# Retention's q and k turned by VectorE and GpSimd instead of TensorE, with the score products later in the pair

## The chip, the cores and the metric

One core of a Trainium2 chip runs the whole program. The metric is the device time of one execution in microseconds; three runs of the kernel before stand below. TensorE, VectorE, ScalarE, GpSimd and SyncE are PE, DVE, ACT, POOL and SP in the rows; PEld is the weight load of TensorE.

## The reference, cut to what matters

One decoder layer over 256 tokens of width 2048: a norm, one wide input projection, three groups of heads (retention 4, gated DeltaNet 6, block attention 6; 128 columns a head), gates, and one output projection. The change touches retention alone, in chunks of 128 tokens:

```python
def retention(q, k, v):
    ...
    scores = jnp.einsum('bhncd,bhnsd->bhncs', q, k) * decay_mat[None, :, None]
    intra = jnp.einsum('bhncs,bhnse->bhnce', scores, v)
    k_w = k * jnp.exp((c - 1 - pos) * log_gamma)[None, :, None, :, None]
    kv = jnp.einsum('bhncd,bhnce->nbhde', k_w, v)
    ...
    cross = jnp.einsum('bhncd,nbhde->bhnce', q_w, s_prev)
    return (intra + cross).reshape(b, h, s, d).astype(in_dtype)
...
y = jnp.concatenate([y_ret, y_gdn, y_moba], axis=-1)
return x + jnp.einsum('bte,ed->btd', y, w_out).astype(x.dtype)
```

The score product contracts over the 128 features of a head, so q and k, which the projection leaves with tokens on the partitions, have to be turned to features on the partitions first.

## The kernel before, in words

TensorE's stream is the two projections, cut into numbered **units** of work: 64 units for each head and for each 512 output columns. From the retention heads on, two units are three matmuls of 512 columns (a float32 weight is split into a high part `w_hi` and a low part `w_lo`; lines 1482, 1484 and 1485). Eight units use one weight tile. For each tile SyncE loads `w_raw` (eight buffers), ScalarE copies the high part (`high_part`, line 454), VectorE subtracts it to get the low part (`low_part`, line 356), and TensorE waits for the low part at the tile's first unit. There are four buffers of split tiles, and both halves are made three tiles ahead: in the programs of ScalarE and VectorE the high part of tile n stands at unit 8(n-3), and the low part at unit 8(n-3)+4. ScalarE's waits until TensorE is done with tile n-4.

The heads' own work stands between these units at places written out by hand. `advance(u)` issues the split work of all units below u, then the next step of the heads is issued; `stream(u)` does the same on TensorE. Each engine runs its list in order, so a step that waits holds up all that stands behind it. Heads go in pairs: three pairs of gated DeltaNet (p = 0 to 2), two of retention (p = 3 and 4), three of block attention. The steps of pair p lie while the units of the next pair stream: its base is unit 128(p+1), that is 512 and 640 for the two retention pairs.

`mix_ret` is the retention pair. TensorE turns q and k by eight transposes into two PSUM banks (at base+6), ScalarE and VectorE copy these to `qT` and `kT`, and then come the four score products ("gram", base+14), two state products ("s1", base+20) and the six output products ("o", base+28). Then follow the head norm, `turn_rows` (a VectorE transpose that turns 32x32 blocks within each group of 32 partitions), and GpSimd's `move_blocks`, 16 copies of 32 partitions by 128 elements that put the blocks in their place. ScalarE and VectorE then split the result into `yT` (`split_rows`). All three engines do this for the output of every retention and block attention pair. `mT` holds the turned blocks; its first eight rows are `turned` and `spread`.

Around pair 3, GpSimd first does `split_y` for the last DeltaNet pair (line 829), after VectorE's `gated_pair` (line 1264) and ScalarE's copy. The gate of a pair is one VectorE instruction (line 1069).

Of the kernel before, what the change touches and what calls it, by code (L numbers as in the profile page):

```python
# [22 lines left out]
ACT = mybir.ActivationFunctionType  # L23
# [78 lines left out]
U_CHAIN = [U_Y[5] + 7 + 34 * _j for _j in range(GDN // 2)]  # L102
TAP_AT = {116: (1, 0), 124: (1, 1), 130: (1, 2), 142: (1, 3), 198: (2, 0), 200: (2, 1), 208: (2, 2), 220: (2, 3),
          222: (3, 0), 236: (3, 1), U_Y[2] + 7: (4, 0), U_Y[2] + 13: (4, 1), U_CHAIN[0] + 2: (5, 0), U_CHAIN[0] + 6: (5, 1)}
U_RET = {"tr": 6, "gram": 14, "s1": 20, "o": 28, "out": 52}
U_MOBA = {"qtr": 5, "ktr": 26, "score": 34, "pt": 54, "o": 62, "out": 72}


# [27 lines left out]
def layer(nc, x, norm_w, w_in, conv_w, a_log, dt_bias, ret_norm_w, gdn_norm_w, q_norm_w, k_norm_w, w_out,  # L136
          table, out):
    ctx = ExitStack()
    with ctx:
# [5 lines left out]
        def S(name):  # L145
            if name not in sems:
                sems[name] = ctx.enter_context(nc.semaphore(name))
            return sems[name]
# [124 lines left out]
        FIRST_ROWS = GDN // 2  # L273
        turned = mT[:, 0:4, :]
        spread = mT[:, 4:8, :]
        kT = kq[:, 0].rearrange("p c k t -> p (c k t)")
        qT = kq[:, 1].rearrange("p c k t -> p (c k t)")

        def tile_at(n):

# [163 lines left out]
        def _(act):  # L444
# [288 lines left out]
            def mix_ret(p, j, base):  # L733
                U = {k: base + v for k, v in U_RET.items()}
                advance(base + 1)
                act.wait_ge(S("ev_done"), TOK_EV + in_rows(p))
                for h in range(2):
                    act.activation(ktok[:, h, :], rows[h][:, 0, 1, :], ACT.Copy,
                                   scale=cst[:, K_KDEC + 2 * j + h:K_KDEC + 2 * j + h + 1]).then_inc(S("r_ktok"), 1)
                advance(U["tr"] + 2)  # L740
                act.wait_ge(S("r_tr"), j + 1)
                act.activation(qT, mx[0][:, :], ACT.Copy).then_inc(S("r_qT"), 1)
                gate_tanh(p)
                advance(U["s1"] + 1)
                act.wait_ge(S("r_s1_psum"), j + 1)
                act.activation(st[:, :, :], mx[3][:, 0:2 * P].rearrange("p (h c) -> p h c", h=2), ACT.Copy).then_inc(S("r_st"), 1)
                advance(U["o"] + 2)
                act.wait_ge(S("o_psum"), p + 1)
                act.activation(os_[:, :, :, :], mx[2][:, :].rearrange("p (h c e) -> p h c e", h=2, c=C), ACT.Copy).then_inc(S("os"), 1)
                squares(p)  # L750
                advance(U["out"] + 20)
                split_rows(p, Y_BLOCK["ret"] + 2 * j, [sm[:, 96 + 2 * j + h:97 + 2 * j + h] for h in range(2)])
# [56 lines left out]
        def _(pool):  # L809
# [61 lines left out]
            def move_blocks(dst, src, done):  # L871

                for d in range(4):
                    if d:
                        pool.wait_ge(S("moved"), moved[0])
                    for q in range(4):
                        a, i = q * QUART, (q ^ d) * QUART
                        ins = pool.tensor_copy(dst[i:i + QUART, :, a:a + QUART], src[a:a + QUART, :, i:i + QUART])  # L878
                        if d < 3:
                            ins.then_inc(S("moved"), 1)  # L880
                            moved[0] += 1
                        else:
                            ins.then_inc(S(done), 1)

            def rms_power(p):
                pool.wait_ge(S("o_ms"), p + 1)
# [17 lines left out]
            for p, (kind, j) in enumerate(PAIRS):  # L904
                if kind == "gdn":
                    if p:
                        split_y(p - 1, Y_BLOCK["gdn"] + 2 * (p - 1))
                    rms_power(p)
                    if p + 1 == GDN // 2:
                        split_y(p, Y_BLOCK["gdn"] + 2 * p)  # L910
                elif kind == "ret":
                    rms_power(p)
                    spread_rows(p)
                else:
                    mix_moba(p, j, 128 * (p + 1))
                    spread_rows(p)
# [3 lines left out]
        def _(dve):  # L920
# [347 lines left out]
            def turn_rows(p):  # L1268
# [2 lines left out]
                    dve.wait_ge(S("otr"), FIRST_ROWS + 4 * (p - FIRST_ROWS))  # L1271
                dve.transpose(turned.rearrange("p n c -> p (n c)"), on[:, :, :, :].rearrange("p h c e -> p (h c e)")).then_inc(S("y_turned"), 1)  # L1272

            def split_rows(p, y0, scales):

                dve.wait_ge(S("yt_hi"), 2 * (p + 1) - GDN)
                if len(scales) == 1:
                    dve.scalar_tensor_tensor(yT[:, y0:y0 + 2, 1, :], spread.rearrange("p (h c) t -> p h (c t)", h=2), scales[0],
                                             yT[:, y0:y0 + 2, 0, :].bitcast(F32), ALU.mult, ALU.subtract).then_inc(S("yt_lo"), 1)
                else:  # L1280
                    for h in range(2):
                        ins = dve.scalar_tensor_tensor(yT[:, y0 + h, 1, :], spread[:, 2 * h:2 * h + 2, :].rearrange("p c t -> p (c t)"), scales[h],
                                                       yT[:, y0 + h, 0, :].bitcast(F32), ALU.mult, ALU.subtract)
                    ins.then_inc(S("yt_lo"), 1)

            def mix_ret(p, j, base):
                U = {k: base + v for k, v in U_RET.items()}
                advance(U["tr"] + 2)
                dve.wait_ge(S("r_tr"), j + 1)
                dve.tensor_copy(kT, mx[1][:, :]).then_inc(S("r_kT"), 1)  # L1290
                advance(U["gram"] + 2)
                dve.wait_ge(S("r_gram"), j + 1)
                for h in range(2):
                    dec = cst[:, K_DECAY + (2 * j + h) * P:K_DECAY + (2 * j + h + 1) * P].unsqueeze(1).broadcast_to([P, C, P])
                    dve.tensor_tensor(aT[:, 2 * h:2 * h + 2, :], mx[2][:, h * T:(h + 1) * T].rearrange("p (c t) -> p c t", c=C), dec,
                                      ALU.mult).then_inc(S("r_at"), 1)
                gate(p)
                advance(U["o"] + 2)
                dve.wait_ge(S("os"), p + 1)
                for h in range(2):  # L1300
                    ins = dve.scalar_tensor_tensor(os_[:, h, 1, :], mx[3][:, (2 + h) * P:(3 + h) * P],
                                                   cst[:, K_QDEC + 2 * j + h:K_QDEC + 2 * j + h + 1],
                                                   os_[:, h, 1, :], ALU.mult, ALU.add)
                ins.then_inc(S("os_full"), 1)
                mean_square(p, False)
                advance(U["o"] + 18)
                norm_out(p, False)
                turn_rows(p)
                advance(U["out"] + 22)
                split_rows(p, Y_BLOCK["ret"] + 2 * j, [sm[:, 96 + 2 * j + h:97 + 2 * j + h] for h in range(2)])  # L1310
# [106 lines left out]
            for p, (kind, j) in enumerate(PAIRS):  # L1417
                if kind == "gdn":
                    chain(p)
                else:  # L1420
                    if PAIRS[p - 1][0] == "gdn":
                        norm_out(p - 1, True)
                        advance(U_CHAIN[p - 1] + 38)
                        gated_pair(p - 1, mx[2], [sm[:, 96 + RET:97 + RET]] * 2)
                    {"ret": mix_ret, "moba": mix_moba}[kind](p, j, 128 * (p + 1))
            advance(64 * GROUPS)
            residual(6)
# [10 lines left out]
        def _(pe):  # L1438
# [313 lines left out]
            def mix_ret(p, j, base):  # L1752
                U = {k: base + v for k, v in U_RET.items()}
                after_gdn = PAIRS[p - 1][0] == "gdn"
                stream(U["tr"])
                pe.wait_ge(S("ev_done"), TOK_EV + in_rows(p))
                if after_gdn:
                    pe.wait_ge(S("yf_done"), p)
                for i, bank in ((1, mx[1]), (0, mx[0])):
                    for n in range(4):  # L1760
                        ins = pe.transpose(bank[:, n * P:(n + 1) * P], rows[n // 2][:, n % 2, i, :], ident)
                ins.then_inc(S("r_tr"), 1)
                stream(U["gram"])
                pe.wait_ge(S("r_qT"), j + 1)
                pe.wait_ge(S("r_kT"), j + 1)
                for n in range(4):
                    ins = pe.matmul(mx[2][:, n * P:(n + 1) * P], feat(kT, n // 2, n % 2), feat(qT, n // 2, n % 2), start=True, stop=True)
                ins.then_inc(S("r_gram"), 1)
                stream(U["s1"])
                if not after_gdn:  # L1770
                    pe.wait_ge(S("yt_lo"), p - GDN // 2)
                pe.wait_ge(S("r_ktok"), 2 * j + 2)
                for h in range(2):
                    ins = pe.matmul(mx[3][:, h * P:(h + 1) * P], ktok[:, h, :], rows[h][:, 0, 2, :], start=True, stop=True)
                ins.then_inc(S("r_s1_psum"), 1)
                stream(U["o"])
                pe.wait_ge(S("r_st"), j + 1)
                for h in range(2):
# [80 lines left out]
```

## Time and profile before

| | us |
|---|---|
| median of three runs (lowest, highest) | 519.87 (519.46, 519.91) |
| span of the profiled execution, first to last instruction | 516.6 |
| what lies around that span, by the median of the runs | 3.3 |
| TensorE busy in the span | 510.8 |
| VectorE busy | 340.7 |
| ScalarE busy | 276.8 |
| GpSimd busy | 129.5 |

TensorE's records overlap, since each matmul starts before the one ahead of it has ended, so its cost in the stream is read from one start to the next and not from the duration of a record. The granted clock is 0.999 of full speed over the span. GpSimd's spans include the time in which a started instruction can't get on. The profiled execution's time outside its span isn't listed by itself; the median of the runs stands for it.

### The profile page before, as it was taken

To read this page: it belongs to the slowest core of one execution; us is meant where nothing else is said; L and a number is where in the kernel's file an instruction comes from. 1 tells how busy PE (TensorE), PEld (TensorE's weight loads), DVE (VectorE), ACT (ScalarE), POOL (GpSimd) and SP (SyncE) were. 2 spreads that over 40 slices of the span, in tenths; PEclk is the share of its full clock that TensorE was granted. 3 is DMA by queue.
4 is the path that set the end of the run, shared out by engine and by line. 5 is a ranking of instruction groups with operands and counts; after the bars stand their busy time and mean duration, and the time that the engine had idled before them with its cause. 6 is when DMAs were issued, how large, how long until landed. Compare 5 with 4: busy or idle time off the path is not lost.

```text
span 516.6 us, 8874 instructions
## 1 busy us (share of the span) xinstructions
PE 510.8 (99%) x3476; PEld 428.9 (83%) x3476; DVE 340.7 (66%) x534; ACT 276.8 (54%) x439; POOL 129.5 (25%) x164
## 2 busy tenths in 40 slices
PE   8999999999999999999999999999999999999996
PEld 6888888888888888888888888888888888888885
DVE  3999999989775867565554555655457555646551
ACT  4776645654247766564545554664556456343340
POOL 5764253315231312110510050105010510230000
PEclk9999999999999999999999999999999999999999
DMA  8999655665845465575677477667765557767711
GB/s 280 312 290 237 176 128 158 180 156 149 214 114 136 124 157 144 149 185 157 174 189 191 124 204 204 166 160 199 185 188 160 169 160 225 213 189 224 250 41 42
DMA packets 146924, 91.69 MB, mean 177 GB/s; under 512 B 7907, under 2 KB 135874, under 8 KB 146882
## 3 DMA queue, kind: packets, MB, share of 16 engines
q1 hardware_dynamic: 143392, 88.94, 62.6%
q10 hardware_dynamic: 3490, 2.18, 1.5%
q8 instruction: 27, 0.44, 0.4%
q14 instruction: 15, 0.12, 0.1%
HBM read 89.00 MB, written 2.10 MB: 176 GB/s over the span
## 4 chain that ended last, share of the span: by engine, by line
PE 95%; DVE 2%; DMA 1%; SPq 1%; ACT 0%; issue 0%; DVEq 0%
PE pj L1482 20%; PE pj L1485 20%; PE pj L1484 20%; PE pj L1460 13%; PE pj L1461 6%; PE pj L1530 2%; DMA w_raw<-in_w_in_dram 1%; PE pj L1539 1%; PE mx L1628 1%; PE pj L1457 1%; DVE w_lo L356 1%; PE mx L1679 1%; PE mx L1661 1%; PE mx L1737 1%; PE mx L1806 1%; PE mx L1636 0%
## 5 line engine op out<-in xcount | busy, mean ns | idle before, releaser
L356 DVE TENSOR_TENSOR w_lo<-w_raw,w_hi 128x1024 fp32r<-128x1024 f32 x160 | 199.9, 1257 | 86.2 <-ACT w_hi L454 85.8
L454 ACT ACTIVATE w_hi<-w_raw 128x1024 fp32r<-128x1024 f32 x159 | 167.5, 1057 | 127.3 <-PE pj L1485 105.1
L1482 PE MATMUL pj<-w_hi,hT 128*128 128x512 f32 x320 | 127.0, 397 | 0.0
L1484 PE MATMUL pj<-w_hi,hT 128*128 128x512 f32 x320 | 125.9, 393 | 0.0
L1485 PE MATMUL pj<-w_lo,hT 128*128 128x512 f32 x320 | 124.9, 390 | 0.0
L1460 PE MATMUL pj<-hT,w_hi 128*128 128x512 f32 x300 | 109.3, 404 | 0.2 <-DVE w_lo L356 0.2
L1461 PE MATMUL pj<-hT,w_lo 128*128 128x256 f32 x300 | 83.9, 280 | 0.0
L1485 PEld LDWEIGHTS pj<-w_lo,hT 128*128 128x128 f32 x320 | 60.1, 188 | 12.4
L1482 PEld LDWEIGHTS pj<-w_hi,hT 128*128 128x128 f32 x320 | 60.1, 188 | 11.9
L1484 PEld LDWEIGHTS pj<-w_hi,hT 128*128 128x128 f32 x320 | 60.2, 188 | 11.5
L1460 PEld LDWEIGHTS pj<-hT,w_hi 128*128 128x128 f32 x300 | 56.3, 188 | 14.2 <-DVE w_lo L356 1.4
L878 POOL COPY mT<-mT 32x128 f32<-32x128 f32 x80 | 38.1, 476 | 77.0 <-DVE mT L1272 72.6
L1461 PEld LDWEIGHTS pj<-hT,w_lo 128*128 128x128 f32 x300 | 56.6, 189 | 0.6
L812 POOL TENSOR_TENSOR sm<-sm,cst 128x8 f32<-128x8 f32 (+2 forms) x12 | 18.1, 1504 | 144.3 <-DVE sm L1320 53.4
L1482 PE MATMUL pj<-w_hi,yT 128*128 128x512 f32 x128 | 50.8, 397 | 0.0
L1485 PE MATMUL pj<-w_lo,yT 128*128 128x512 f32 x128 | 50.2, 392 | 0.0
L1484 PE MATMUL pj<-w_hi,yT 128*128 128x512 f32 x128 | 49.9, 390 | 0.0
L849 POOL TENSOR_TENSOR ev<-ev 128x256 f32<-128x256 f32 x22 | 24.7, 1123 | 75.6 <-ACT ev L469 75.6
L998 DVE SCALAR_TENSOR_TENSOR big<-raw,pcol,big 128x256 f32<-128x256 f32 x54 | 32.8, 610 | 1.3
L1485 PEld LDWEIGHTS pj<-w_lo,yT 128*128 128x128 f32 x128 | 24.0, 188 | 5.5
L1484 PEld LDWEIGHTS pj<-w_hi,yT 128*128 128x128 f32 x128 | 24.0, 188 | 5.2
L1482 PEld LDWEIGHTS pj<-w_hi,yT 128*128 128x128 f32 x128 | 24.1, 188 | 4.8
(243 smaller groups left out, 518.7 us busy)
## 6 DMA issues: line engine op xcount, KB each, us to landing
w_raw<-in_w_in_dram SPq DMA_DIRECT2D x256, 256.0 KB, 3.4
w_raw<-in_w_out_dram SPq DMA_DIRECT2D x64, 256.0 KB, 3.9
big<-in_x_dram SPq DMA_DIRECT2D x9, 256.0 KB, 5.2
out_dram<-sq ACTq DMA_DIRECT2D x7, 256.0 KB, 5.8
big<-in_x_dram SPq DMA_DIRECT2D x3, 512.0 KB, 7.6
cst<-table_dram SPq DMA_DIRECT2D x1, 682.0 KB, 9.6
big<-in_x_dram SPq DMA_DIRECT2D x2, 128.0 KB, 2.7
out_dram<-sq ACTq DMA_DIRECT2D x1, 128.0 KB, 2.7
```

What stands on the lines that cost most here:

```text
L356: eng.tensor_tensor(w_lo[:, n % NSPLIT, :], w_raw[:, n % NRAW, :], w_hi[:, n % NSPLIT, :].bitcast(F32), ALU.subtract).then_inc(S("lo"), 1)
L454: act.activation(w_hi[:, n % NSPLIT, :], w_raw[:, n % NRAW, :], ACT.Copy).then_inc(S("hi_done"), 1)
L812: return pool.tensor_tensor(sm[:, dst:dst + n], sm[:, src:src + n], cst[:, K_POW:K_POW + n], ALU.pow)
L849: pool.tensor_tensor(ev[:, n % 2, 0:T], ev[:, n % 2, 0:T], ev[:, n % 2, T:2 * T], ALU.add).then_inc(S("halves"), 1)
L878: ins = pool.tensor_copy(dst[i:i + QUART, :, a:a + QUART], src[a:a + QUART, :, i:i + QUART])
L998: ins = dve.scalar_tensor_tensor(dst, raw_of(j, h, i, slice(k, k + T)), tap, dst, ALU.mult, ALU.add)
L1460: pe.matmul(pj[s][:, :], high, hT[:, kc].rearrange("p a t -> p (a t)"), start=first, stop=False)
L1461: ins = pe.matmul(pj[s][:, 0:T], low, hT[:, kc, 0, :], start=False, stop=False)
L1482: ins = pe.matmul(bank[:, :], src[:, kc, 0, tok], hi[:, k, :], start=first, stop=False)
L1484: pe.matmul(bank[:, :], src[:, kc, 1, tok], hi[:, k, :], start=False, stop=False)
L1485: ins = pe.matmul(bank[:, :], src[:, kc, 0, tok], lo[:, k, :], start=False, stop=last)
L1530: pe.matmul(pj[s][:, :], block_of(hi, 0, s, k), hT[:, TK * t + k].rearrange("p a t -> p (a t)"), start=t == 0 and k == 0, stop=False)
```

## The change

The eight transposes of a retention pair, the two PSUM banks that they filled and the two copies out of them are gone. In their place VectorE turns q and k of one head (both chunks, 512 elements a partition) in 32x32 blocks into four free rows of `mT` (`turn_qk`), and GpSimd copies the blocks into `kq`, where the products read them (`spread_qk`, 16 copies a head through `move_blocks`). The four rows serve both heads, so head 1 is turned only when head 0 is copied. The state products move ahead of the score products; the score products go from base+14 to base+44, the output products from base+28 to base+58, and the split of the output by 30 units as well. `qT` and `kT` change places in `kq`.

```diff
--- before.py
+++ after.py
@@ -102,7 +102,7 @@
 U_CHAIN = [U_Y[5] + 7 + 34 * _j for _j in range(GDN // 2)]
 TAP_AT = {116: (1, 0), 124: (1, 1), 130: (1, 2), 142: (1, 3), 198: (2, 0), 200: (2, 1), 208: (2, 2), 220: (2, 3),
           222: (3, 0), 236: (3, 1), U_Y[2] + 7: (4, 0), U_Y[2] + 13: (4, 1), U_CHAIN[0] + 2: (5, 0), U_CHAIN[0] + 6: (5, 1)}
-U_RET = {"tr": 6, "gram": 14, "s1": 20, "o": 28, "out": 52}
+U_RET = {"gate": 8, "s1": 20, "gram": 44, "o": 58, "out": 82}
 U_MOBA = {"qtr": 5, "ktr": 26, "score": 34, "pt": 54, "o": 62, "out": 72}
 
 
@@ -273,8 +273,18 @@
         FIRST_ROWS = GDN // 2
         turned = mT[:, 0:4, :]
         spread = mT[:, 4:8, :]
-        kT = kq[:, 0].rearrange("p c k t -> p (c k t)")
-        qT = kq[:, 1].rearrange("p c k t -> p (c k t)")
+        qT = kq[:, 0].rearrange("p c k t -> p (c k t)")
+        kT = kq[:, 1].rearrange("p c k t -> p (c k t)")
+        turned_qk = mT[:, 8:12, :]
+
+        def head_qk(h):
+
+            return kq[:, :].rearrange("p s c k t -> p s (c k t)")[:, :, 2 * h * P:2 * (h + 1) * P].rearrange("p s (c t) -> p c s t", c=C)
+
+        def qk_sets(j, h):
+
+            return 4 * (2 * j + h + 1)
+
 
         def tile_at(n):
 
@@ -737,9 +747,7 @@
                 for h in range(2):
                     act.activation(ktok[:, h, :], rows[h][:, 0, 1, :], ACT.Copy,
                                    scale=cst[:, K_KDEC + 2 * j + h:K_KDEC + 2 * j + h + 1]).then_inc(S("r_ktok"), 1)
-                advance(U["tr"] + 2)
-                act.wait_ge(S("r_tr"), j + 1)
-                act.activation(qT, mx[0][:, :], ACT.Copy).then_inc(S("r_qT"), 1)
+                advance(U["gate"])
                 gate_tanh(p)
                 advance(U["s1"] + 1)
                 act.wait_ge(S("r_s1_psum"), j + 1)
@@ -875,12 +883,23 @@
                         pool.wait_ge(S("moved"), moved[0])
                     for q in range(4):
                         a, i = q * QUART, (q ^ d) * QUART
-                        ins = pool.tensor_copy(dst[i:i + QUART, :, a:a + QUART], src[a:a + QUART, :, i:i + QUART])
+                        ins = pool.tensor_copy(dst[i:i + QUART, ..., a:a + QUART], src[a:a + QUART, ..., i:i + QUART])
                         if d < 3:
                             ins.then_inc(S("moved"), 1)
                             moved[0] += 1
                         else:
                             ins.then_inc(S(done), 1)
+
+            def spread_qk(p, j, h):
+
+                pool.wait_ge(S("r_turned"), 2 * j + h + 1)
+                pool.wait_ge(S("o_psum"), p)
+                if j:
+                    pool.wait_ge(S("otr"), FIRST_ROWS + 4 * (p - FIRST_ROWS))
+                else:
+                    pool.wait_ge(S("y_lo"), GDN // 2)
+                move_blocks(head_qk(h), turned_qk.rearrange("p (c s) e -> p c s e", c=C), "r_qk")
+                pool.wait_ge(S("r_qk"), qk_sets(j, h))
 
             def rms_power(p):
                 pool.wait_ge(S("o_ms"), p + 1)
@@ -909,6 +928,8 @@
                     if p + 1 == GDN // 2:
                         split_y(p, Y_BLOCK["gdn"] + 2 * p)
                 elif kind == "ret":
+                    for h in range(2):
+                        spread_qk(p, j, h)
                     rms_power(p)
                     spread_rows(p)
                 else:
@@ -1271,6 +1292,14 @@
                     dve.wait_ge(S("otr"), FIRST_ROWS + 4 * (p - FIRST_ROWS))
                 dve.transpose(turned.rearrange("p n c -> p (n c)"), on[:, :, :, :].rearrange("p h c e -> p (h c e)")).then_inc(S("y_turned"), 1)
 
+            def turn_qk(p, j, h):
+
+                dve.wait_ge(S("ev_done"), TOK_EV + in_rows(p) - 2 + 2 * h)
+                if 2 * j + h:
+                    dve.wait_ge(S("r_qk"), qk_sets(j, h) - 4)
+                dve.transpose(turned_qk.rearrange("p (c s) e -> p c (s e)", c=C),
+                              rows[h][:, :, 0:2, :].rearrange("p c s e -> p c (s e)")).then_inc(S("r_turned"), 1)
+
             def split_rows(p, y0, scales):
 
                 dve.wait_ge(S("yt_hi"), 2 * (p + 1) - GDN)
@@ -1285,16 +1314,16 @@
 
             def mix_ret(p, j, base):
                 U = {k: base + v for k, v in U_RET.items()}
-                advance(U["tr"] + 2)
-                dve.wait_ge(S("r_tr"), j + 1)
-                dve.tensor_copy(kT, mx[1][:, :]).then_inc(S("r_kT"), 1)
+                advance(base + 1)
+                turn_qk(p, j, 1)
+                advance(U["gate"] + 4)
+                gate(p)
                 advance(U["gram"] + 2)
                 dve.wait_ge(S("r_gram"), j + 1)
                 for h in range(2):
                     dec = cst[:, K_DECAY + (2 * j + h) * P:K_DECAY + (2 * j + h + 1) * P].unsqueeze(1).broadcast_to([P, C, P])
                     dve.tensor_tensor(aT[:, 2 * h:2 * h + 2, :], mx[2][:, h * T:(h + 1) * T].rearrange("p (c t) -> p c t", c=C), dec,
                                       ALU.mult).then_inc(S("r_at"), 1)
-                gate(p)
                 advance(U["o"] + 2)
                 dve.wait_ge(S("os"), p + 1)
                 for h in range(2):
@@ -1422,6 +1451,8 @@
                         norm_out(p - 1, True)
                         advance(U_CHAIN[p - 1] + 38)
                         gated_pair(p - 1, mx[2], [sm[:, 96 + RET:97 + RET]] * 2)
+                    if kind == "ret":
+                        turn_qk(p, j, 0)
                     {"ret": mix_ret, "moba": mix_moba}[kind](p, j, 128 * (p + 1))
             advance(64 * GROUPS)
             residual(6)
@@ -1752,27 +1783,21 @@
             def mix_ret(p, j, base):
                 U = {k: base + v for k, v in U_RET.items()}
                 after_gdn = PAIRS[p - 1][0] == "gdn"
-                stream(U["tr"])
+                stream(U["s1"])
                 pe.wait_ge(S("ev_done"), TOK_EV + in_rows(p))
                 if after_gdn:
                     pe.wait_ge(S("yf_done"), p)
-                for i, bank in ((1, mx[1]), (0, mx[0])):
-                    for n in range(4):
-                        ins = pe.transpose(bank[:, n * P:(n + 1) * P], rows[n // 2][:, n % 2, i, :], ident)
-                ins.then_inc(S("r_tr"), 1)
+                else:
+                    pe.wait_ge(S("yt_lo"), p - GDN // 2)
+                pe.wait_ge(S("r_ktok"), 2 * j + 2)
+                for h in range(2):
+                    ins = pe.matmul(mx[3][:, h * P:(h + 1) * P], ktok[:, h, :], rows[h][:, 0, 2, :], start=True, stop=True)
+                ins.then_inc(S("r_s1_psum"), 1)
                 stream(U["gram"])
-                pe.wait_ge(S("r_qT"), j + 1)
-                pe.wait_ge(S("r_kT"), j + 1)
+                pe.wait_ge(S("r_qk"), qk_sets(j, 1))
                 for n in range(4):
                     ins = pe.matmul(mx[2][:, n * P:(n + 1) * P], feat(kT, n // 2, n % 2), feat(qT, n // 2, n % 2), start=True, stop=True)
                 ins.then_inc(S("r_gram"), 1)
-                stream(U["s1"])
-                if not after_gdn:
-                    pe.wait_ge(S("yt_lo"), p - GDN // 2)
-                pe.wait_ge(S("r_ktok"), 2 * j + 2)
-                for h in range(2):
-                    ins = pe.matmul(mx[3][:, h * P:(h + 1) * P], ktok[:, h, :], rows[h][:, 0, 2, :], start=True, stop=True)
-                ins.then_inc(S("r_s1_psum"), 1)
                 stream(U["o"])
                 pe.wait_ge(S("r_st"), j + 1)
                 for h in range(2):
```

On VectorE, the rows of the program around pair 3 before, from the last DeltaNet pair's gated product (`yf`) to the output products' state part (`os`); L356 is the low part of a tile, L1290 the copy of `kT`, L1295 the decayed scores, L1069 the gate:

```order
L1264 SCALAR_TENSOR_TENSOR yf<-mx,sm,big 128x256 x2
L356 TENSOR_TENSOR w_lo<-w_raw,w_hi 128x1024 x3
L1290 COPY kq<-mx 128x512
L356 TENSOR_TENSOR w_lo<-w_raw,w_hi 128x1024
L1295 TENSOR_TENSOR aT<-mx,cst 128x256 x2
L1069 SCALAR_TENSOR_TENSOR big<-big,raw 128x512
L356 TENSOR_TENSOR w_lo<-w_raw,w_hi 128x1024 x2
L1301 SCALAR_TENSOR_TENSOR os<-mx,cst,os 128x128 x2
```

And the same place of the changed kernel, where L366 is the low part, L1300 the new transpose, L1090 the gate and L1325 the decayed scores:

```order
L1285 SCALAR_TENSOR_TENSOR yf<-mx,sm,big 128x256 x2
L1300 STREAM_TRANSPOSE mT<-raw 128x512
L366 TENSOR_TENSOR w_lo<-w_raw,w_hi 128x1024 x2
L1300 STREAM_TRANSPOSE mT<-raw 128x512
L366 TENSOR_TENSOR w_lo<-w_raw,w_hi 128x1024
L1090 SCALAR_TENSOR_TENSOR big<-big,raw 128x512
L366 TENSOR_TENSOR w_lo<-w_raw,w_hi 128x1024 x5
L1325 TENSOR_TENSOR aT<-mx,cst 128x256 x2
```

The second transpose stands ahead of the low part of tile 67 and of the gate, and five low parts (tiles 68 to 72) stand between the gate and the scores, where one stood between the copy of `kT` and the scores.

On GpSimd, from the last `split_y` (`yT`) on, before; L812 is a small power on `sm`, L878 the block copies of `move_blocks`:

```order
L829 TENSOR_TENSOR yT<-yf,yT 128x2x256
L812 TENSOR_TENSOR sm<-sm,cst 128x4
L878 COPY mT<-mT 32x4x32 x16
L812 TENSOR_TENSOR sm<-sm,cst 128x4
L878 COPY mT<-mT 32x4x32 x16
```

And in the changed kernel, where L837, L820 and L886 are the same lines:

```order
L837 TENSOR_TENSOR yT<-yf,yT 128x2x256
L886 COPY kq<-mT 32x2x2x32 x32
L820 TENSOR_TENSOR sm<-sm,cst 128x4
L886 COPY mT<-mT 32x4x32 x16
L886 COPY kq<-mT 32x2x2x32 x32
L820 TENSOR_TENSOR sm<-sm,cst 128x4
L886 COPY mT<-mT 32x4x32 x16
```

Each pair has 32 more copies, 16 a head, ahead of its power; those of the second pair stand behind the 16 copies of the first pair's output.

## Rows read from the trace of the kernel before

**Rows 1.** The page: busy time, shares of the chain, the high part's group

```profile
PE 510.8 (99%) x3476; PEld 428.9 (83%) x3476; DVE 340.7 (66%) x534; ACT 276.8 (54%) x439; POOL 129.5 (25%) x164
...
PE 95%; DVE 2%; DMA 1%; SPq 1%; ACT 0%; issue 0%; DVEq 0%
...
L454 ACT ACTIVATE w_hi<-w_raw 128x1024 fp32r<-128x1024 f32 x159 | 167.5, 1057 | 127.3 <-PE pj L1485 105.1
```

**Rows 2.** TensorE's waits, longest first: us in total, times, longest

```profile
PE pj L1547 <- POOL er L814: 1.3, 1, 1.3
...
```

**Rows 3.** Timeline of TensorE, pair 3 and pair 4's start: start, us, operation

```profile
232.00 0.39 PE L1485 MATMUL pj<-w_lo,hT 128*128 128x512 f32 x1
232.23 1.03 PE L1761 MATMUL mx<-cst,raw 128*128 128x128 f32 x8
...
233.33 0.40 PE L1484 MATMUL pj<-w_hi,hT 128*128 128x512 f32 x1
...
235.61 0.39 PE L1485 MATMUL pj<-w_lo,hT 128*128 128x512 f32 x1
...
236.96 0.40 PE L1484 MATMUL pj<-w_hi,hT 128*128 128x512 f32 x1
...
238.59 0.40 PE L1485 MATMUL pj<-w_lo,hT 128*128 128x512 f32 x1
...
239.49 0.39 PE L1484 MATMUL pj<-w_hi,hT 128*128 128x512 f32 x1
...
242.03 0.60 PE L1779 MATMUL mx<-st,kq 128*128 128x128 f32 x4
...
279.44 1.04 PE L1761 MATMUL mx<-cst,raw 128*128 128x128 f32 x8
```

**Rows 4.** Timeline of GpSimd: split_y, two sets of copies, single copies

```profile
227.44 1.55 POOL L829 TENSOR_TENSOR yT<-yf,yT 128x512 fp32r<-128x512 f32 x1 [5.08 <-ACT yT L595]
...
251.91 8.35 POOL L878 COPY mT<-mT 32x128 f32<-32x128 f32 x16 [4.08 <-DVE mT L1272]
...
448.02 9.53 POOL L878 COPY mT<-mT 32x128 f32<-32x128 f32 x16 [21.55 <-DVE mT L1272]
...
251.91 1.19 POOL L878 COPY mT<-mT 32x128 f32<-32x128 f32 x1 [4.08 <-DVE mT L1272]
253.16 0.29 POOL L878 COPY mT<-mT 32x128 f32<-32x128 f32 x1
253.51 0.29 POOL L878 COPY mT<-mT 32x128 f32<-32x128 f32 x1
...
254.55 1.17 POOL L878 COPY mT<-mT 32x128 f32<-32x128 f32 x1
...
257.51 1.37 POOL L878 COPY mT<-mT 32x128 f32<-32x128 f32 x1
```

**Rows 5.** Low parts (line 356) within two sets of copies: window, busy (count)

```profile
251.91:260.26 8.35, 3.58 (x3) 1.00 0.74 192
...
448.02:457.55 9.53, 4.82 (x4) 1.00 0.73 224
```

**Rows 6.** Timeline of VectorE around pair 3

```profile
225.82 0.87 DVE L1264 SCALAR_TENSOR_TENSOR yf<-mx,sm,big 128x256 f32<-128x256 f32 x2 [0.81 <-PE mx L1749]
226.62 1.21 DVE L356 TENSOR_TENSOR w_lo<-w_raw,w_hi 128x1024 fp32r<-128x1024 f32 x1
228.81 1.26 DVE L356 TENSOR_TENSOR w_lo<-w_raw,w_hi 128x1024 fp32r<-128x1024 f32 x1 [0.98 <-ACT w_hi L454]
...
237.60 0.68 DVE L1069 SCALAR_TENSOR_TENSOR big<-big,raw 128x512 f32<-128x512 f32 x1
...
251.14 0.71 DVE L1272 STREAM_TRANSPOSE mT<-on 128x512 f32<-128x512 f32 x1
...
254.27 1.31 DVE L356 TENSOR_TENSOR w_lo<-w_raw,w_hi 128x1024 fp32r<-128x1024 f32 x1 [1.31 <-ACT w_hi L454]
...
261.24 0.88 DVE L1282 SCALAR_TENSOR_TENSOR yT<-mT,sm,yT 128x256 fp32r<-128x256 f32 x2 [2.51 <-ACT yT L731]
```

More of the change, by code:

```diff
@@ L1758, in mix_ret @@
                     pe.wait_ge(S("yf_done"), p)
-                for i, bank in ((1, mx[1]), (0, mx[0])):
-                    for n in range(4):
-                        ins = pe.transpose(bank[:, n * P:(n + 1) * P], rows[n // 2][:, n % 2, i, :], ident)
-                ins.then_inc(S("r_tr"), 1)
-                stream(U["gram"])
-                pe.wait_ge(S("r_qT"), j + 1)
-                pe.wait_ge(S("r_kT"), j + 1)
-                for n in range(4):
-                    ins = pe.matmul(mx[2][:, n * P:(n + 1) * P], feat(kT, n // 2, n % 2), feat(qT, n // 2, n % 2), start=True, stop=True)
-                ins.then_inc(S("r_gram"), 1)
-                stream(U["s1"])
-                if not after_gdn:
+                else:
                     pe.wait_ge(S("yt_lo"), p - GDN // 2)
@@ L1775, in mix_ret @@
                 ins.then_inc(S("r_s1_psum"), 1)
+                stream(U["gram"])
+                pe.wait_ge(S("r_qk"), qk_sets(j, 1))
+                for n in range(4):
+                    ins = pe.matmul(mx[2][:, n * P:(n + 1) * P], feat(kT, n // 2, n % 2), feat(qT, n // 2, n % 2), start=True, stop=True)
+                ins.then_inc(S("r_gram"), 1)
                 stream(U["o"])
```

## The prediction

> **What bounds the kernel now.** I read the page first. TensorE is busy 99% of the span and is 95% of the chain that ended last [rows 1]. The list of its waits begins with 1.3 us, at the program's start, and falls from there [rows 2]. So in the stage of the retention pairs TensorE waits for nothing: whatever leaves its stream is gained in full, and whatever makes it wait is paid in full. Other engines count only where they would make it wait.
>
> The timeline of TensorE prices the stream [rows 3]. The start at 232.00 is the last matmul before the eight transposes of pair 3, and 233.33 is the second one behind them. From 233.33 to 235.61 there are ten matmuls, so 0.228 us from start to start. A unit is a matmul and a half, 0.342 us, and a tile of eight units is 2.73 us.
>
> **What leaves TensorE.** From 232.00 to 233.33 is 1.33 us for two matmuls (0.455 us) and the transposes: **0.875 us a pair, 1.75 us in all**. The same reading gives 0.90 us for the score products (235.61 to 236.96) and 0.445 us for the state products (238.59 to 239.49) [rows 3]. These two move and cost the same elsewhere.
>
> The two copies out of PSUM leave ScalarE and VectorE, which TensorE doesn't wait for, so they give nothing here.
>
> **What is added.** VectorE turns 512 elements a partition twice a pair. The transpose it does today on as many takes 0.71 us, and GpSimd starts 0.06 us after its end (251.14 to 251.91) [rows 4, 6]. The price of the new one lies between nothing and a multiple of this; I take 0.71, since element count and blocks are the same.
>
> GpSimd copies 16 blocks a head. Undisturbed, copies start 0.346 us apart (253.16, 253.51) [rows 4], so a set of 16 is 5.54 us. The new copies have one more dimension (32x2x2x32). Bounds: 0.29 us each, a copy's own record, and 1.16 us each, what `split_y` needs for its whole 512 elements once it gets on (below) [rows 4]. I take 0.346, since elements, partitions and runs of 32 are alike.
>
> But sets take 8.35 and 9.53 us, not 5.54 [rows 4]. The long copies explain it: those at 251.91, 254.55 and 257.51 took 1.19, 1.17 and 1.37 us in place of 0.29. VectorE's low part of 254.27 ends at 255.58, and the copy that began at 254.55 ends at 255.72, just behind it [rows 4, 6]. Three low parts lie in the first set and four in the second [rows 5]. **A low part holds the copies up by about 0.95 us** (0.90, 0.88 and 1.08 over 0.29); 5.54 + 3 x 0.95 = 8.39 and 5.54 + 4 x 0.95 = 9.34 come near both sets.
>
> The Trainium skill, "SBUF — State Buffer", section "Who interferes with whom", has a rule that speaks against the change: a VectorE instruction with two SBUF inputs and a GpSimd instruction that reads SBUF exclude each other, and whichever starts second waits for the whole of the first. The trace agrees in kind. Taken at its word a low part would cost its whole 1.23 us and the sum below would be an estimated 528; the rows say 0.95, and I go by them.
>
> The gate (line 1069, 0.68 us [rows 6]) reads two SBUF tiles like the low part. Here it costs the copies between nothing and 0.68; I take 0.5, the low part's proportion.
>
> **Pair 3.** When must the score products be served? TensorE reaches unit 518 at 232.23, now without the transposes. Fourteen units to the state products at unit 532: 237.01. Plus 0.445 and 24 units to unit 556: **due at 245.65**.
>
> When are they served?
>
> - VectorE ends the gated product at 226.69 [rows 6], turns head 0 (to 227.4), then makes the low part of tile 65 (226.62 before), to about 228.55.
> - `split_y` on GpSimd starts at 227.44 [rows 4]. Before, it ended at 228.99, 1.16 us after the low part that began at 226.62 and ended at 227.83. So now it ends at 229.7, and the low part of tile 66 runs behind it.
> - Set for head 0: 5.54 + 0.95 to 236.2. Meanwhile VectorE stands at the second transpose. Behind it queue the low parts of tiles 67 on and the gate. TensorE needs tile 67 at unit 536, 238.8; it is ready at 238.1. This stall is covered by 0.7 us.
> - Turning head 1 and the hand-over, 0.77: 237.0.
> - Set for head 1: while it runs VectorE catches up on tiles 67 to 71, and tile 72 becomes possible too (ScalarE's high part of 1.06 us [rows 1] starts at unit 552, 244.3, so the low part starts at 245.4, before the set ends). 5.54 + 6 x 0.95 + 0.5 = 11.75: **248.75**.
>
> So TensorE waits 3.1 us at the score products. The weight loads on SP wait for low parts eight tiles back; a delay of some 5 us there meets about 15 us until the tile is used, so it costs nothing.
>
> **Pair 4.** From 248.75: 0.90 and 14 units to the output products at 254.45. Before, these started at 242.03 and the split of the output ended at 262.12, 20.09 later [rows 3, 6]. Its 16 copies now meet four low parts instead of three, as the split at unit 614 comes with the tiles in another place: 275.5. Head 0 is turned behind that (276.25). Its set meets tiles 80 to 82: 5.54 + 2.85, to 284.65. Turn and hand-over: 285.4. Head 1's set again meets six low parts and the gate: 297.15. Due: pair 4 began 47.21 behind pair 3 (279.44, 232.23) [rows 3], less its transposes 46.34, so 295.1. **TensorE waits 2.1 us.** The low part of tile 83, queued behind the second transpose, is ready at 286.7, and TensorE needs it at unit 664, some 288.
>
> The later output phase adds to ScalarE: two evacuations of the next head now stand right behind its squares. The low part of tile 75 then comes some 3 us ahead of its use, so this costs nothing; without the cover it would be the 1.4 us of these evacuations. Block attention shifts as a whole.
>
> **Sum.** -1.75 + 3.1 + 2.1 = +3.45. On the profile's span, 516.6 + 3.45 = 520.05; 3.3 us lie around it. Against the median of the runs, 519.87, this is **523.3 us**.
>
> **Rivals.**
>
> *The blocks are there in time* (faster). For: both sets and the turn need 5.54 + 0.77 + 5.54 = 11.85 us undisturbed, and pair 3 has 245.65 - 229.7 = 15.95. Then only the transposes' saving is left: 519.87 - 1.75 = 518.1. It decides by the hold: seven low parts and the gate must cost under 4.1 us, that is about 0.55 us a low part. Against: three copies that each lost 0.88 us or more, and VectorE must do the low parts in that time, since TensorE eats a tile every 2.73 us.
>
> *Only pair 3 is exposed.* Pair 4 starts its turning after its own predecessor's output, and my chain to there is the longest. If it is 2 us shorter, or the set meets two low parts fewer, pair 4 waits for nothing: -1.75 + 3.1, 521.2.
>
> *Dearer copies.* The fourth dimension costs 0.05 us a copy, 0.8 a set, 1.6 a pair: 523.3 + 3.2 = 526.5. No row shows such a copy, neither for nor against.
>
> **Chances.** Forecast 0.53, in time 0.20, only pair 3 0.12, dearer copies 0.15. Range 520.3 to 527.0: it leaves out the case of the blocks in time, 0.20; its low end is pair 3 alone with a hold of 0.84 us, its upper end the dearer copies. The forecast's own range, by holds of 0.85 to 1.05 us carried through both pairs, is 521.4 to 525.0. A measurement of this kernel can tell about 0.2%, 1 us, from no change. Faster by more: 0.20. Within: 0.08, the low side of pair 3 alone. Slower: 0.72.
>
> **What the profile after would show.** The eight transposes gone; TensorE's list of waits led by the first score product, some 3 us at pair 3 and 2 at pair 4, released by GpSimd's last copy. Sets for head 1 of about 11 to 12 us with copies of over 1 us, against 6 to 7 for head 0 of pair 3, where VectorE stands waiting. VectorE's wait at the second transpose 6 us long. I am wrong if single copies aren't near 0.29 us, if low parts stop delaying them, or if TensorE waits for a low part at tile 67 or 83 rather than at the scores.

## The result and the profile after

The changed kernel took 522.74 us (median of five runs, 521.67 to 523.67), against 519.57 us before (five runs, 519.08 to 519.91). The ratio is 1.006, with a 95% interval of 1.0049 to 1.0071: 3.2 us slower. The profiled execution has a span of 521.1 us, 4.5 us longer than that of [rows 1]; it took 522.91 us. What lies around the span is 1.8 us in all five runs. In the runs of the kernel before whose spans are listed it is about 2.1 us, and not the 3.3 us of the table above, which sets the span of one execution against the median of others. So the profiled execution of before took an estimated 516.6 + 2.1 = 518.7 us, 1.2 us under its median, and the 4.5 us overstate what the change costs.

The page after, first the busy times, then the shares of the chain that ended last:

```profile
PE 511.4 (98%) x3460; PEld 428.8 (82%) x3460; DVE 342.3 (66%) x536; ACT 275.4 (53%) x437; POOL 167.3 (32%) x228
...
PE 42%; POOL 2%; issue 0%; DVE 0%; DVEq 0%
```

GpSimd is busy 38 us longer than in [rows 1]; its 64 new copies take 33.2 us of that. GpSimd is now in the chain; in [rows 1] it wasn't. The chain after is followed back only to the copies of pair 4 (285.10 us), so its shares can't be set against those before. TensorE's 16 transposes are gone from the count (3460 for 3476).

The list of TensorE's waits (us in total, times, longest) answers to [rows 2]. Its new head is the score products, released by GpSimd's copies:

```profile
PE mx L1799 <- POOL kq L886: 3.6, 2, 2.3
PE pj L1578 <- POOL er L822: 1.3, 1, 1.3
...
```

TensorE's timeline shows both places; it answers to [rows 3]. At pair 3:

```profile
245.91 0.39 PE L1516 MATMUL pj<-w_lo,hT 128*128 128x512 f32 x1
248.61 1.89 PE L1799 MATMUL mx<-kq 128*128 128x128 f32 x8 [2.31 <-POOL kq L886]
250.15 0.77 PE L1513 MATMUL pj<-w_hi,hT 128*128 128x512 f32 x1
250.72 0.63 PE L1515 MATMUL pj<-w_hi,hT 128*128 128x512 f32 x1
251.15 0.63 PE L1516 MATMUL pj<-w_lo,hT 128*128 128x512 f32 x1
...
252.36 0.39 PE L1516 MATMUL pj<-w_lo,hT 128*128 128x512 f32 x1
```

And at pair 4:

```profile
296.38 0.39 PE L1516 MATMUL pj<-w_lo,hT 128*128 128x512 f32 x1
298.03 1.16 PE L1799 MATMUL mx<-kq 128*128 128x128 f32 x8 [1.26 <-POOL kq L886]
298.94 0.48 PE L1513 MATMUL pj<-w_hi,hT 128*128 128x512 f32 x1
299.25 0.40 PE L1515 MATMUL pj<-w_hi,hT 128*128 128x512 f32 x1
```

From start to start the stream loses 2.70 - 0.23 = 2.47 us at pair 3 and 1.65 - 0.23 = 1.42 at pair 4. But pair 3 loses more: behind the wait matmuls of 512 columns start 0.43 us apart (250.72, 251.15) instead of 0.23. The granted clock says why. The stretches after (span; busy time of TensorE, of its weight load, VectorE, ScalarE and GpSimd; then the granted clock as a share of 2.4 GHz, the share of the transfers, and GB/s):

```profile
248.00:249.00 1.00, 0.39 (x2) 0.39 (x3) 0.00 (x0) 0.00 (x0) 0.49 (x2) 0.92 1.07 245
249.00:252.00 3.00, 3.00 (x12) 2.62 (x11) 0.76 (x2) 0.00 (x0) 0.00 (x0) 0.50 0.64 176
252.00:253.00 1.00, 1.00 (x5) 0.87 (x4) 0.00 (x0) 0.16 (x1) 0.00 (x0) 0.88 0.00 0
```

TensorE had idled at the wait; then it ran some 3 us at 1.2 GHz. At pair 4, after the shorter wait, it didn't (1.00 from 298 to 301).

GpSimd's timeline answers to [rows 4]. The five longer records are `split_y`, head 0 and head 1 of pair 3, and head 0 and head 1 of pair 4:

```profile
227.96 2.14 POOL L837 TENSOR_TENSOR yT<-yf,yT 128x512 fp32r<-128x512 f32 x1 [5.08 <-ACT yT L605]
230.27 6.25 POOL L886 COPY kq<-mT 32x128 f32<-32x128 f32 x16 [0.17 <-POOL yT L837]
237.46 11.09 POOL L886 COPY kq<-mT 32x128 f32<-32x128 f32 x16 [0.94 <-POOL kq L886]
...
277.63 8.16 POOL L886 COPY kq<-mT 32x128 f32<-32x128 f32 x16 [2.54 <-DVE mT L1300]
286.73 11.24 POOL L886 COPY kq<-mT 32x128 f32<-32x128 f32 x16 [0.94 <-POOL kq L886]
...
231.74 0.29 POOL L886 COPY kq<-mT 32x128 f32<-32x128 f32 x1
...
237.46 1.14 POOL L886 COPY kq<-mT 32x128 f32<-32x128 f32 x1 [0.94 <-POOL kq L886]
238.66 0.64 POOL L886 COPY kq<-mT 32x128 f32<-32x128 f32 x1
239.35 1.17 POOL L886 COPY kq<-mT 32x128 f32<-32x128 f32 x1
240.58 1.17 POOL L886 COPY kq<-mT 32x128 f32<-32x128 f32 x1
241.82 1.17 POOL L886 COPY kq<-mT 32x128 f32<-32x128 f32 x1
```

VectorE's timeline through head 1's set, answering to [rows 6]:

```profile
236.63 0.71 DVE L1300 STREAM_TRANSPOSE mT<-raw 128x512 f32<-128x512 f32 x1 [5.44 <-POOL kq L886]
237.27 1.18 DVE L366 TENSOR_TENSOR w_lo<-w_raw,w_hi 128x1024 fp32r<-128x1024 f32 x1
238.37 0.78 DVE L1090 SCALAR_TENSOR_TENSOR big<-big,raw 128x512 f32<-128x512 f32 x1
239.07 3.77 DVE L366 TENSOR_TENSOR w_lo<-w_raw,w_hi 128x1024 fp32r<-128x1024 f32 x3
243.41 1.34 DVE L366 TENSOR_TENSOR w_lo<-w_raw,w_hi 128x1024 fp32r<-128x1024 f32 x1 [0.57 <-ACT w_hi L464]
246.13 1.24 DVE L366 TENSOR_TENSOR w_lo<-w_raw,w_hi 128x1024 fp32r<-128x1024 f32 x1 [1.38 <-ACT w_hi L464]
```

VectorE stands 5.44 us, then does six low parts and the gate while the set runs. An undisturbed copy takes 0.29 us as before; one that meets a low part takes 1.14 or 1.17, one that meets the gate 0.64. While three low parts run one behind the other (from 239.07, 3.77 us), one copy gets through beside each (239.35, 240.58, 241.82).

### The profile page after: what moved, and what is told of

Read it like the earlier page. It is cut to its first block and busy times, and to the rows that moved or that the text cites. A ratio compares the mean times of both kernels' runs of the same rounds, so it can differ in the third digit from the quotient of the medians.

```text
span 521.1 us, 8915 instructions
## 1 busy us (share of the span) xinstructions
PE 511.4 (98%) x3460; PEld 428.8 (82%) x3460; DVE 342.3 (66%) x536; ACT 275.4 (53%) x437; POOL 167.3 (32%) x228
## 5 line engine op out<-in xcount | busy, mean ns | idle before, releaser
L366 DVE TENSOR_TENSOR w_lo<-w_raw,w_hi 128x1024 fp32r<-128x1024 f32 x160 | 200.6, 1264 | 68.9 <-ACT w_hi L464 68.7
L886 POOL COPY mT<-mT 32x128 f32<-32x128 f32 x80 | 40.1, 501 | 74.9 <-DVE mT L1293 70.5
L820 POOL TENSOR_TENSOR sm<-sm,cst 128x8 f32<-128x8 f32 (+2 forms) x12 | 19.7, 1643 | 104.6 <-DVE sm L1349 42.3
L886 POOL COPY kq<-mT 32x128 f32<-32x128 f32 x64 | 33.2, 519 | 8.1 <-DVE mT L1300 2.5
L1515 PEld LDWEIGHTS pj<-w_hi,yT 128*128 128x128 f32 x128 | 24.0, 188 | 5.2
```

The source lines that it names most:

```text
L366: eng.tensor_tensor(w_lo[:, n % NSPLIT, :], w_raw[:, n % NRAW, :], w_hi[:, n % NSPLIT, :].bitcast(F32), ALU.subtract).then_inc(S("lo"), 1)
L820: return pool.tensor_tensor(sm[:, dst:dst + n], sm[:, src:src + n], cst[:, K_POW:K_POW + n], ALU.pow)
L886: ins = pool.tensor_copy(dst[i:i + QUART, ..., a:a + QUART], src[a:a + QUART, ..., i:i + QUART])
L1515: pe.matmul(bank[:, :], src[:, kc, 1, tok], hi[:, k, :], start=False, stop=False)
```

## The experiments

With the profile after in hand, two theories stood against each other. Mine: TensorE waits for the blocks, which VectorE's instructions with two SBUF inputs hold up, and pays again in clock. The rivals: the output phase 30 units later costs the time, or VectorE's stand at the second transpose does, or its load as such.

**Only the places moved.** The kernel before with its transposes, and the steps where the change has them (the gate's place on VectorE too):

```diff
-U_RET = {"tr": 6, "gram": 14, "s1": 20, "o": 28, "out": 52}
+U_RET = {"tr": 6, "s1": 20, "gram": 44, "o": 58, "out": 82}
```

> The kernel before with its transposes left on TensorE, and only the places moved as in the change: state products, then score products at unit 44, output products at 58, split at 82. Blocks theory (TensorE waits at the score products for GpSimd's copies, which VectorE's low parts hold up, and runs at the lower clock after the longer wait): no blocks here, so TensorE waits for nothing and the time is that of before, 519.6 us within 0.5. Rival, the shift of the output phase by 30 units costs (evacuations behind the squares, the split near the pair's end): slower than before by 2 to 5 us, 522 to 524.5, since this kernel keeps the shift and lacks the saving.

519.78 us, against 519.66 for before on the same chip; ratio 1.0 (0.999 to 1.0009). TensorE waits for nothing in these stages. The later phase costs nothing that shows (at most 0.5 us by the interval), so what the change costs has to come with the blocks.

**Score products later.** The changed kernel with them at 48, and then at 53 with the output products moved by one unit:

```diff
-U_RET = {"gate": 8, "s1": 20, "gram": 44, "o": 58, "out": 82}
+U_RET = {"gate": 8, "s1": 20, "gram": 48, "o": 58, "out": 82}
```

> The changed kernel with the score products at unit 48 instead of 44. Blocks theory: they are due 1.37 us later while the copies end at the same time, so the wait of 2.3 us at pair 3 becomes about 1, that of 1.3 us at pair 4 goes, and the clock holds as after pair 4's wait: before - 1.75 + 1.0 = 518.8. Rival, the shift of the output phase: it stays where it is, so the time stays at that of the change, 522.7.

518.89 us, 0.9988 (0.9977 to 0.9998). One wait is left, 0.9 us at pair 3, and none at pair 4:

```profile
PE mx L1799 <- POOL kq L886: 0.9, 1, 0.9
```

```diff
-U_RET = {"gate": 8, "s1": 20, "gram": 44, "o": 58, "out": 82}
+U_RET = {"gate": 8, "s1": 20, "gram": 53, "o": 59, "out": 83}
```

> The changed kernel with the score products at unit 53, output products at 59 and split at 83. Blocks theory: due 3.07 us later than at 44, more than either wait, so both waits go and what is left is the transposes' saving: before - 1.75 = 517.8, 0.9966 of before. Rival, the shift of the output phase: a unit later still, so 522.7 or more.

517.45 us, 0.996 (0.9947 to 0.9974). Its list of waits has no score product any more, while head 1's set is as long as at 44:

```profile
PE pj L1578 <- POOL er L822: 1.3, 1, 1.3
PE mx L1710 <- issue: 0.8, 1, 0.8
PE pj L1561 <- DVE hT L977: 0.4, 1, 0.4
```

```profile
237.92 11.09 POOL L886 COPY kq<-mT 32x128 f32<-32x128 f32 x16 [0.94 <-POOL kq L886]
```

So the copies needn't be faster, only awaited later. This version beats both kernels: 2.2 us under before, with the 1.75 us of the transposes well inside the interval (1.4 to 2.8 us). By the spans alone it is 1.9 us (medians 515.7 and 517.6). The other 0.3 us lie around the span: 2.1 us in the kernel before and in the one with only the places moved, 1.8 us in the changed kernel and all its variants. Why is not shown.

**Both heads turned at once.** Head 1 gets four rows of `mT` of its own. They are those of `spread`, hence the new wait for `yt_lo`:

```diff
-        turned_qk = mT[:, 8:12, :]
+        turned_qk = [mT[:, 8:12, :], mT[:, 4:8, :]]
...
-                if 2 * j + h:
-                    dve.wait_ge(S("r_qk"), qk_sets(j, h) - 4)
+                if j:
+                    dve.wait_ge(S("r_qk"), qk_sets(j - 1, h))
+                    dve.wait_ge(S("yt_lo"), j)
...
```

> The changed kernel with four more rows of mT for head 1's turned blocks, so that VectorE turns both heads without standing still and GpSimd copies 32 blocks in one go. Blocks theory: the two sets meet about the same number of low parts, and only the hand-over of 0.94 us between them goes: waits of about 1.3 us at pair 3 and 0.3 at pair 4, no lower clock, before - 1.75 + 1.6 + 0.1 = 519.5. Rival, VectorE's stand at the second transpose (5.4 and 4.8 us) is what makes the blocks late: both waits go, 517.8.

519.87 us, 0.9999 (0.9988 to 1.0009). VectorE no longer stands (0.44 us left at the second transpose, for the rows of head 1). Yet GpSimd's 32 copies of pair 3 take 17.57 us in one go, against 6.25 + 0.94 + 11.09 = 18.28 with the hand-over between the sets, and TensorE still waits 1.6 us there:

```profile
PE mx L1800 <- POOL kq L886: 1.6, 1, 1.6
```

```profile
230.93 17.57 POOL L886 COPY kq<-mT 32x128 f32<-32x128 f32 x32 [0.17 <-POOL yT L837]
```

VectorE's stand isn't the whole cause. At pair 3 the copies meet seven low parts and the gate as in the change, the low parts only a little earlier; of the wait of 2.3 us, 0.7 go. At pair 4 the 1.3 us do go: from first copy to last it takes 18.78 us instead of 8.16 + 0.94 + 11.24 = 20.34, with eight low parts met instead of nine. The clock stays at 1.00 behind the shorter wait, and so the kernel is level with before, 2.9 us under the change. The forecast of the blocks theory, 519.5, was near, though the waits fell as 1.6 and 0 and not as 1.3 and 0.3.

**What holds the copies: extra work on VectorE.** Four instructions a pair, while head 1's set runs, into a tile that nothing reads; first subtractions of two SBUF inputs, then transposes of one:

```diff
+                advance(base + 36)
+                spare = [sq[:, i].rearrange("p c k t -> p (c k t)") for i in range(2)]
+                for n in range(4):
+                    if 4 * j + n:
+                        dve.wait_ge(S("extra"), 4 * j + n)
+                    dve.tensor_tensor(spare[1], spare[0], spare[0], ALU.subtract).then_inc(S("extra"), 1)
```

> The changed kernel with four more VectorE subtractions a pair, each of two SBUF inputs of 512 elements (0.68 us), into a tile that nothing reads, while GpSimd copies head 1's blocks. Hold theory (a VectorE instruction with two SBUF inputs holds the copies up for its time): the set for head 1 becomes 2.1 us longer in each pair, the waits 4.4 and 3.4 us, and the lower clock follows pair 4's wait as well: the change + 2.1 + 2.1 + 1.7 = 528.6. Rival, VectorE's load or its lateness as such makes the blocks late: as much as with transposes of the same length.

```diff
-                    dve.tensor_tensor(spare[1], spare[0], spare[0], ALU.subtract).then_inc(S("extra"), 1)
+                    dve.transpose(spare[1], spare[0]).then_inc(S("extra"), 1)
```

> The same place and length as the extra subtractions, with four VectorE transposes of 512 elements (0.71 us, one SBUF input each). Hold theory: they don't hold the copies up, so the set for head 1 stays at 11.1 us, the waits at 2.3 and 1.3 us, and the time at that of the change, 522.7. Rival, VectorE's load as such: as slow as the extra subtractions, some 528.

With subtractions 527.4 us, 1.0157 (1.0141 to 1.0173); with transposes 523.44, 1.008 (1.0063 to 1.0097), whose interval overlaps the change's. Head 1's set at pair 3 and TensorE's waits, first with subtractions:

```profile
237.25 12.59 POOL L886 COPY kq<-mT 32x128 f32<-32x128 f32 x16 [0.94 <-POOL kq L886]
```

```profile
PE mx L1805 <- POOL kq L886: 6.5, 2, 3.8
```

and with transposes:

```profile
238.53 11.09 POOL L886 COPY kq<-mT 32x128 f32<-32x128 f32 x16 [0.94 <-POOL kq L886]
```

```profile
PE mx L1805 <- POOL kq L886: 3.6, 2, 2.3
```

Equal time on VectorE (2.96 and 2.94 us), but only the subtractions make the set longer, by 1.5 us. I had expected 2.1: the copy behind a subtraction of 512 elements took 0.67 us, 0.38 more than alone, and four of these are 1.5. The Trainium skill, "SBUF — State Buffer", section "Who interferes with whom", says the same of the kinds: two SBUF inputs contend with a GpSimd instruction that reads SBUF, and one input outside the two-port modes doesn't. The trace agrees, 12.59 against 11.09 us.

**TensorE kept busy during pair 3's wait.**

```diff
+                if j == 0:
+                    for _ in range(20):
+                        pe.transpose(mx[0][:, 0:P], ident, ident)
                 pe.wait_ge(S("r_qk"), qk_sets(j, 1))
```

> The changed kernel with 20 transposes of the identity into a free PSUM bank (2 us of TensorE work that nothing reads) ahead of pair 3's wait for the blocks. Clock theory (after pair 3's wait of 2.3 us TensorE ran 3 to 4 us at half its clock, which cost 1.7 us): the clock holds, the score products come as late as before, 1.7 us are won, 521.0. Rival, the slow matmuls after the wait have another cause (the blocks' copies, the transfers): 522.7 as before.

522.0 us, 1.005 (1.0035 to 1.0065). In the profiled execution the transposes fill the wait but for 0.1 us (they end at 249.16, head 1's set at 249.23), so the score products come as late as before: 246.59 to 249.29 is 2.70 us again. The clock is at 1.00 (first the stretch: span, TensorE's busy time, clock, share of the transfers, GB/s), with matmuls 0.23 us apart straight behind the score products:

```profile
249.00:252.00 3.00, 2.88 (x18) 1.00 0.84 220
```

```profile
246.59 0.39 PE L1516 MATMUL pj<-w_lo,hT 128*128 128x512 f32 x1
...
249.29 1.16 PE L1802 MATMUL mx<-kq 128*128 128x128 f32 x8
250.21 0.48 PE L1513 MATMUL pj<-w_hi,hT 128*128 128x512 f32 x1
250.52 0.40 PE L1515 MATMUL pj<-w_hi,hT 128*128 128x512 f32 x1
250.75 0.40 PE L1516 MATMUL pj<-w_lo,hT 128*128 128x512 f32 x1
...
295.47 0.39 PE L1516 MATMUL pj<-w_lo,hT 128*128 128x512 f32 x1
```

The median is 0.7 us under the change's, not 1.7, and the intervals overlap, so the medians alone don't settle the clock's price. The clock doesn't fall in every execution: the change's five runs had a mean clock of 0.997, 0.998, 0.997, 1.0 and 0.997 at 522.91, 522.74, 523.67, 521.67 and 522.63 us. The four here had 0.999 to 1.0. In the kernel with extra transposes the profiled execution had the same wait of 2.31 us and kept its clock:

```profile
249.00:252.00 3.00, 2.32 (x14) 1.00 0.99 250
```

```profile
246.98 0.39 PE L1522 MATMUL pj<-w_lo,hT 128*128 128x512 f32 x1
249.68 1.16 PE L1805 MATMUL mx<-kq 128*128 128x128 f32 x8 [2.31 <-POOL kq L886]
250.59 0.48 PE L1519 MATMUL pj<-w_hi,hT 128*128 128x512 f32 x1
250.91 0.40 PE L1521 MATMUL pj<-w_hi,hT 128*128 128x512 f32 x1
251.14 0.40 PE L1522 MATMUL pj<-w_lo,hT 128*128 128x512 f32 x1
...
295.86 0.39 PE L1522 MATMUL pj<-w_lo,hT 128*128 128x512 f32 x1
```

There the third matmul behind the score products starts 1.46 us after them, and in the change 2.54 us (248.61, 251.15).

The price can be read over the whole stretch from the last matmul ahead of pair 3's wait to the last ahead of pair 4's. In the change it is 50.47 us (245.91 to 296.38); with the transposes in the wait it is 48.88 (246.59 to 295.47), and with extra transposes on VectorE it is 48.88 as well (246.98 to 295.86). So with the same waits the lower clock cost 1.6 us. The spans of the change and of the kernel with the wait filled differ by 0.9 us only, because in these two executions the latter reaches pair 3 0.68 us later; whether that holds for the medians is not shown. Why the clock falls in one execution and not in the other is open, too. Since it also held behind an idle wait, one profile doesn't show that the filling held it; the mean clocks of the four runs speak for it.

## Why the prediction came out right, and where its terms were off

The sum said 523.3 us, the range 520.3 to 527.0; measured 522.74. The mechanism of the blocks was right, shown from four sides: the places alone cost nothing, later score products remove the waits one after the other, two-input work on VectorE lengthens the copies, and one-input work doesn't. By its own steps:

- **The transposes' saving, 1.75 us:** 2.2 us by the kernel with late score products (1.4 to 2.8). Right within what it can tell.
- **The copies at 0.346 us each, four dimensions or three:** right, 0.29 us for a record as before. This takes the rival of dearer copies away.
- **Head 0 of pair 3, served at 236.2:** the profiled execution is 0.52 us later than that of before already at the gated product (226.34 against 225.82 of [rows 6]); less that, the set ended at 236.0. Turn and hand-over took 0.94 us and not 0.77.
- **No wait for a low part at tiles 67 and 83:** none above 0.2 us is in the list.
- **Head 1's set, 11.75 us:** mis-sized, 11.09 and 11.24. Six low parts and the gate it met, as forecast, but in a row of low parts one costs a copy 0.85 to 0.88 us (1.14 and 1.17 for 0.29) instead of 0.95, and the gate 0.35 instead of 0.5.
- **TensorE's waits, 3.1 and 2.1 us:** mis-sized through the set. The stream lost 2.47 and 1.42 us.
- **The clock:** a term that was left out, though the waits that bring it were forecast. In the profiled execution the score products and the matmuls behind them took some 1.6 us longer at pair 3 than with the same wait at full clock (from the score products to the sixth matmul 3.75 us; 2.15 us in the kernel with extra transposes).

Set against the medians, -1.75 + 2.47 + 1.42 is +2.1 us, or +1.8 with the 0.3 us around the span. Some 1.1 to 1.4 us are left to the measured +3.2. The 1.6 us of the clock in most executions fit that, and the one execution whose clock stayed at 1.0 took 521.67 us, +2.1; no run isolates it in the medians. So the sum is near partly by luck: two terms were 1.3 us too large together where one of about that size was missing. The rival of blocks in time failed on the hold: it needed under 0.55 us a low part, and 0.85 to 0.88 were measured. The rival with only pair 3 exposed came true not at unit 44 but at 48.

## What to carry to other kernels

Work taken off the bounding engine gains only if what replaces it is there in time; set its due place by the slow engine's time with its disturbances, not by its busy time alone (16 copies: 5.5 us alone, 11 beside the weight split). When a consumer waits for it, first look whether the consumer can stand later in the stream: nine units later, with the output products one unit later, turned 0.6% slower into 0.4% faster.

## What the runs showed of the hardware that was not expected

After a wait of 2.3 us TensorE's granted clock was 0.50 (1.2 GHz) for about 3 us in one execution and 1.00 in another; after waits of 1.3 and 1.6 us it stayed at 1.00. With subtractions added it was at 0.50 after both waits, 3.80 and 2.65 us. A short stall can so cost the stall and more than half of it again (2.47 us, then 1.6).
